# A delta rule's four chunks in one stage, bias rows computed beside a projection, and convolution taps over eight chunks

**Profiler page.** The page is one execution under the profiler, slowest core; times in us unless marked ns, Lnnn a source line. Parts: engine busy times, 40 slices in busy tenths (PEclk is TensorE's granted clock), DMA queues, the critical chain, the costliest instruction groups (busy, mean ns, idle before and its releaser), DMA issues. The chain is left out here.

```text
span 4168.0 us, 66811 instructions
## 1 busy us (share of the span) xinstructions
PE 3871.9 (93%) x25800; PEld 3432.0 (82%) x25800; DVE 2506.2 (60%) x3711; ACT 1628.9 (39%) x2067; POOL 81.7 (2%) x117
## 2 busy tenths in 40 slices
PE   8989789989889999999999999898998779999999
PEld 8975589987568888888888888797998669898889
DVE  5589655458955656556565655543695545565454
ACT  4214334341344545444454444433343114343353
POOL 0002000000000000000000000000000000000000
PEclk9999999999999999999999999998998889999999
DMA  6443244343466566565665655454332005443335
GB/s 220 152 144 132 88 160 165 127 142 120 168 212 212 183 212 208 187 212 183 213 201 188 212 188 192 135 181 172 112 128 80 2 2 178 158 143 126 119 120 166
DMA packets 183419, 650.30 MB, mean 156 GB/s; under 512 B 24904, under 2 KB 27464, under 8 KB 180944
## 3 DMA queue, kind: packets, MB, share of 16 engines
q1 hardware_dynamic: 180960, 625.64, 45.4%
q0 software_dynamic: 2016, 19.92, 1.3%
q10 hardware_dynamic: 144, 0.52, 0.0%
HBM read 622.93 MB, written 23.09 MB: 155 GB/s over the span
## 5 line engine op out<-in xcount | busy, mean ns | idle before, releaser
L2592 DVE TENSOR_TENSOR dense_weights_trailing<-weight_ring,dense_weights_leading 128x1024 fp32r<-128x1024 f32 x512 | 624.0, 1224 | 562.6 <-ACT dense_weights_leading L2556 561.8
L420 DVE TENSOR_TENSOR held_trailing<-weight_ring,held_leading 128x1024 fp32r<-128x1024 f32 x440 | 537.4, 1227 | 500.3 <-ACT held_leading L415 497.8
L2556 ACT ACTIVATE dense_weights_leading<-weight_ring 128x1024 fp32r<-128x1024 f32 x512 | 538.5, 1058 | 685.0 <-PE dense_down L2546 351.3
L415 ACT ACTIVATE held_leading<-weight_ring 128x1024 fp32r<-128x1024 f32 x440 | 464.5, 1058 | 789.1 <-PE lin_in_acc L548 245.8
L2524 PE MATMUL dense_up<-pe_parts,dense_weights_leading 128*128 128x512 f32 x2048 | 722.3, 400 | 24.3 <-DVE dense_weights_trailing L2592 17.6
L2546 PE MATMUL dense_down<-dense_weights_leading,dense_act_parts 128*128 128x512 f32 x2048 | 630.9, 389 | 0.0
L2524 PE MATMUL dense_up<-pe_parts,dense_weights_trailing 128*128 128x256 f32 x2048 | 554.0, 281 | 2.0 <-issue 2.0
L2524 PEld LDWEIGHTS dense_up<-pe_parts,dense_weights_leading 128*128 128x128 f32 x2048 | 378.7, 188 | 120.7 <-issue 25.1
L2546 PEld LDWEIGHTS dense_down<-dense_weights_leading,dense_act_parts 128*128 128x128 f32 x2048 | 384.5, 188 | 79.5
L2546 PE MATMUL dense_down<-dense_weights_trailing,dense_act_parts 128*128 128x512 f32 x1024 | 398.5, 389 | 0.0
L2524 PEld LDWEIGHTS dense_up<-pe_parts,dense_weights_trailing 128*128 128x128 f32 x2048 | 387.5, 189 | 10.1
(11 more groups left out here) (721 smaller groups left out, 6581.0 us busy)
## 6 DMA issues: line engine op xcount, KB each, us to landing
weight_ring<-in_w_experts SPq DMA_DIRECT2D x512, 512.0 KB, 4.2
weight_ring<-in_w_in SPq DMA_DIRECT2D x176, 512.0 KB, 3.3
weight_ring<-in_w_out SPq DMA_DIRECT2D x112, 512.0 KB, 4.3
weight_ring<-in_w_att SPq DMA_DIRECT2D x64, 512.0 KB, 3.3
weight_ring<-in_w_gate SPq DMA_DIRECT2D x40, 512.0 KB, 3.3
weight_ring<-in_w_key SPq DMA_DIRECT2D x32, 512.0 KB, 3.2
weight_ring<-in_w_value SPq DMA_DIRECT2D x32, 512.0 KB, 3.3
weight_ring<-in_w_query SPq DMA_DIRECT2D x32, 512.0 KB, 3.6
```

The source lines that it names most:

```text
L415: self.nc.scalar.activation(leading, x, ACT.Copy).then_inc(self.led, 1)
L420: return self.nc.vector.tensor_tensor(trailing, x, leading.bitcast(F32), ALU.subtract)
L2556: nc.scalar.activation(ring.leading[:, b], ring.ring[:, b], ACT.Copy).then_inc(split_led, 1)
L2592: v.tensor_tensor(ring.trailing[:, b], ring.ring[:, b], ring.leading[:, b].bitcast(F32), ALU.subtract).then_inc(ring.split, 1)
```

**Timings so far.**

| | us |
|---|---|
| median of 3 runs (4173.77 to 4180.54) | 4178.24 |
| the profiled execution | 4169.69 |
| its span in the profile | 4168.0 |
| PE busy | 3871.9 (93%) |
| DVE busy | 2506.2 (60%) |
| ACT busy | 1628.9 (39%) |

**Task.**

```python
def gated_delta_chunked(q, k, v, g, beta):
    ...
    g = jnp.cumsum(g, axis=-1)
    decay = jnp.where(lower_incl, jnp.exp(jnp.where(lower_incl, diff, 0.0)), 0.0)
    m = jnp.where(strict, jnp.einsum('bhncd,bhnsd->bhncs', k_beta, k) * decay, 0.0)
    t_inv = lax.linalg.triangular_solve(eye + m, ..., lower=True, unit_diagonal=True)
    u = t_inv @ (v * beta[..., None])
    w = t_inv @ (k_beta * jnp.exp(g)[..., None])
    a_intra = jnp.where(lower_incl, jnp.einsum('bhncd,bhnsd->bhncs', q, k) * decay, 0.0)
    def step(state, inp):
        v_new = u_c - jnp.einsum('bhcd,bhde->bhce', w_c, state)
        o = jnp.einsum('bhcd,bhde->bhce', q_d, state) + jnp.einsum('bhcs,bhse->bhce', a_c, v_new)
        state = state * jnp.exp(gl)[..., None, None] + jnp.einsum('bhcd,bhce->bhde', k_d, v_new)
```

**Change tried.** The delta rule becomes one stage, `delta_items`. The four chunks come in the order forward 0, backward 1, forward 1, backward 0, so that the first two start fresh and the last two continue them; m_t, a_t, qd and the state are kept twice. While chunk n is inverted, the engines take turns, between the groups of a level, of the tail of chunk n-1 and the prologue of chunk n+1. PE has a turn after the first transposes and after each join and each halving, 12 in all, DVE 12, ACT 7. The big products go by turns into two halves of a PSUM tensor; a product may be written when the one two before it has been taken. The scaling of vb and kb moves from DVE to ACT, one activation for each head; the copies of w and v_new move to ACT in two groups. The exponential eg and qd are made for second chunks only. y is written in place of m_t.

The bias rows and the weight become `BiasRowsBeside`, turns beside the projection att2, the store issued by ACT. In the convolution a tap runs over all 8 chunks, without a loop, and each operation waits for its own predecessor, eight back.

```diff
+                begun = chain.n
+                for tap in range(CONV_WIDTH):
+                    for c in range(chunks):
+                        here, seen = out[:, c:c + 1], mixed[:, c:c + 1, tap:tap + SEQ]
+                        w = weights[:, c * CONV_WIDTH + tap:c * CONV_WIDTH + tap + 1]
+                        if tap == 0:
+                            ins = nc.vector.tensor_scalar(here, seen, w, bias[:, c:c + 1], ALU.mult, ALU.add)
+                        else:
+                            dve.wait_ge(step, begun + (tap - 1) * chunks + c + 1)
+                            ins = nc.vector.scalar_tensor_tensor(out=here, in0=seen, scalar=w, in1=here,
+                                                                 op0=ALU.mult, op1=ALU.add)
+                        ins.then_inc(step, 1)
...
-def write_bias_rows(k, scratch):
...
+class BiasRowsBeside:
...
+    def on_tensor(self, pe):
+        yield from idle(12)
+        pe.wait_ge(self.here, 16)
+        self.k.nc.tensor.matmul(self.banks[0:8, 0], self.table[:], self.k.const("onehot")[0:BUCKETS],
+                                start=True, stop=True).then_inc(self.made, 1)
+        yield
+    def on_scalar(self, act):
+        yield from idle(16)
+        act.wait_ge(self.copied, 1)
+        act.dma_start(self.scratch, self.rows[:]).then_inc(self.stored, 16)
+        yield
+        act.wait_ge(self.dotted, 1)
+        self.k.nc.scalar.activation(self.dots[:], self.dots[:], ACT.Exp).then_inc(self.raised, 1)
+        yield from idle(16)
...
+        yield from idle(13)
+        dve.wait_ge(self.made, 1)
+        v.tensor_copy(self.rows[:], self.banks[0:8, 0]).then_inc(self.copied, 1)
+        yield
...
+def delta_items(k, q, kk, k_tok, v_tok, beta, log_decay, out, spare):
...
+    fresh = lambda n: n < 2
...
+    tail_jobs = lambda n: [(n, j) for j in (("v", "o", "s") if fresh(n) else ("w", "v", "o"))]
+    fills = prologue_jobs(0)
+    for n in range(4):
+        fills += (tail_jobs(n - 1) if n > 0 else []) + (prologue_jobs(n + 1) if n < 3 else [])
+    fills += tail_jobs(3)
+    at = {job: f for f, job in enumerate(fills)}
+    nth = lambda n, job: n - 1 if job == "w" else n + 1
     with Stage(nc, "delta") as s:
-        gc, ec, kc, el, bc = (s.sb(n, [P, H]) for n in ("gc", "ec", "kc", "el", "bc"))
...
+        big = s.ps("big", [P, 2, H, P])
...
+        def wait_taken(eng, n, job):
+            eng.wait_ge(taken[job], nth(n, job) * (2 if job in ("w", "v") else 1))
+        def filled(eng, n, job, g=1):
+            eng.wait_ge(made[job], 2 * (nth(n, job) - 1) + (g + 1))
+            return big[:, at[n, job] % 2]
...
+                    f = at[n, job]
+                    if f >= 2:
+                        wait_taken(pe, *fills[f - 2])
+                    return big[:, f % 2]
+                def prologue(n):
+                    cols, toks, t = cols_of(n), toks_of(n), items[n][1]
+                    ps = claim(n, "rows")
                     for g in range(2):
-                        pe.wait_ge(folded, i * 2 + (g + 3))
                         for h in heads_of(g):
...
+                def tail(n):
+                    p, own = n % 2, state[items[n][0]]
+                    y = m_t[p]
+                    if not fresh(n):
+                        ps = claim(n, "w")
+                        pe.wait_ge(kb_made, n + 1)
+                        pe.wait_ge(level_in, 2 * (n + 1))
+                        for g in range(2):
+                            for h in heads_of(g):
+                                mm = nc.tensor.matmul(ps[:, h], kb[p][:, h], y[:, h], start=True, stop=True)
+                            mm.then_inc(made["w"], 1)
...
+                    ps = claim(n, "v")
...
+                    if not fresh(n):
+                        wait_taken(pe, n - 2, "s")
+                    for g in range(2):
+                        if not fresh(n):
+                            pe.wait_ge(taken["w"], 2 * (n - 2) + (g + 1))
+                        for h in heads_of(g):
+                            mm = nc.tensor.matmul(ps[:, h], y[:, h], vb[p][:, h], start=True, stop=fresh(n))
+                            if not fresh(n):
+                                mm = nc.tensor.matmul(ps[:, h], w_t[:, h], own[:, h], start=False, stop=True)
+                        mm.then_inc(made["v"], 1)
+                    yield
+                    ps = claim(n, "o")
+                    wait_taken(pe, n, "kq")
+                    if not fresh(n):
+                        pe.wait_ge(scaled, n - 1)
+                    for g in range(2):
+                        pe.wait_ge(taken["v"], 2 * n + (g + 1))
...
+                def beside(n):
+                    yield from tail(n - 1) if n > 0 else idle(3)
+                    if n < 3:
+                        yield from prologue(n + 1)
...
+                for _ in prologue(0):
+                    pass
+                for n in range(4):
+                    turns = beside(n)
+                    for g in range(2):
+                        pe.wait_ge(folded, FOLDS * n + (g + 1))
+                        for h in heads_of(g):
+                            for rows in (lower, upper):
+                                mm = nc.tensor.matmul(ab[rows, g, 1, h % (H // 2)], b_c[rows, h], k.const("ident")[rows, rows],
+                                                      start=True, stop=True)
+                        mm.then_inc(turned, 1)
+                    next(turns, None)
+                    for i in range(LEVELS - 1):
+                        join(n, i)
+                        next(turns, None)
+                        halve(n, i)
+                        if i < LEVELS - 2:
+                            next(turns, None)
+                    for _ in turns:
+                        pass
+                for _ in tail(3):
+                    pass
             @block.scalar
             def _(act):
...
+                def scale_heads(to, src, by, heads):
+                    for h in heads:
+                        ins = nc.scalar.activation(to[:, h], src[:, h * P:(h + 1) * P], ACT.Copy, scale=by[:, h:h + 1])
+                    return ins
+                def prologue(n):
+                    p, t = n % 2, items[n][1]
+                    if not fresh(n):
+                        ps = filled(act, n, "rows")
+                        if n == 3:
...
+                    yield
+                    if fresh(n):
+                        act.wait_ge(decayed, n + 1)
+                    else:
+                        act.wait_ge(based, n - 1)
+                        filled(act, n - 2, "s")
+                    by = kc[:, p] if fresh(n) else bc[:, p]
...
+                        yield
                     for g in range(2):
-                        act.wait_ge(joined, i * 2 + (g + 1))
-                        nc.scalar.activation(group(z_c, g), group(ps_a, g)[:, :, 0:HALF], ACT.Copy).then_inc(zed, 1)
-                for g in range(2):
-                    act.wait_ge(joined, (LEVELS - 2) * 2 + (g + 1))
-                    nc.scalar.activation(group(z_c, g)[made_at], group(ps_a, g)[made_at, :, 0:HALF], ACT.Copy).then_inc(zed, 1)
+                        ps = filled(act, n, "v", g)
+                        nc.scalar.activation(group(v_new, g), group(ps, g), ACT.Copy).then_inc(taken["v"], 1)
+                    yield
...
+                        nc.scalar.activation(m_c[rows], m_t[n % 2][rows, :, rows], ACT.Copy).then_inc(compacted, 1)
+                    next(turns, None)
+                    for i in range(LEVELS - 1):
+                        rows = made_at if i == LEVELS - 2 else slice(0, P)
+                        for g in range(2):
+                            act.wait_ge(joined, JOINS * n + 2 * i + (g + 1))
+                            nc.scalar.activation(group(z_c, g)[rows], ab[rows, g, 0], ACT.Copy).then_inc(zed, 1)
+                        next(turns, None)
+                    for _ in turns:
...
+                def prologue(n):
+                    p, cols, toks = n % 2, cols_of(n), toks_of(n)
+                    last = P - 1 if items[n][0] == 0 else 0
+                    ps = filled(dve, n, "rows")
+                    if not fresh(n):
+                        dve.wait_ge(eged, n - 1)
+                    for h in heads_of(0):
+                        v.tensor_scalar(dt[:, h], ps[:, h], gc[:, n, h:h + 1], 0.0, ALU.subtract, ALU.min)
+                    yield
+                    for h in heads_of(1):
+                        ins = v.tensor_scalar(dt[:, h], ps[:, h], gc[:, n, h:h + 1], 0.0, ALU.subtract, ALU.min)
+                    if fresh(n):
+                        ins = tt(kc[:, p], ps[:, :, last:last + 1].rearrange("p h a -> p (h a)"), gc[:, n], ALU.subtract)
+                    ins.then_inc(taken["rows"], 1)
+                    yield
+                    dve.wait_ge(decayed, n + 1)
+                    shaped = counted(tt(dt[:], dt[:], over_heads(mask_of("upto", n)), ALU.mult))
...
```

(100 more changed lines are left out.)

376 lines of the change are left out of this document (157 added, 219 removed).

**Outcome.** The edit saved 1.5% of the run time.

The changed kernel takes **4114.3 us** (median of 4 runs, 4113.2 to 4122.9), the kernel before beside it 4179.4 (4173.8 to 4181.7): a ratio of 0.9847, 95% interval 0.9834 to 0.9860, 1.5% faster. Forecast were 4107 and a range of 4092 to 4134. The profiled execution took 4114.66 us (span 4113.0), that of before 4169.69: 55.0 less where 71.0 were forecast.

What follows compares the result with a forecast made beforehand. PE, busy 93% of the span, bounds the kernel, so only waits could go: delta rule 59.4, bias rows 7.4 and convolution 4.2 make 71.0 us less than the median 4178.2, hence 4107 us, range 4092 to 4134.

Steps and rivals of the forecast that it cites:

- a filled level: Delta rule: an inversion level with two fills on PE would take 4.6 to 5.0 us; over 6 us would prove it wrong.
- a change of form: Delta rule: PE switching between 64x64 tiles and the full array costs 0.08 us, 60 changes, 4.8 us.
- Convolution: Taps over 8 chunks: DVE done near 272, but ACT's last eviction ends the stage; 4.2 us less.
- Bias rows: Bias rows and lambda moved beside att2: 8.30 us removed between dv2 and in2, 0.9 added to att2; 7.4 us less.
- Waits of the fills: Delta rule: each fill waits until the fill two before is taken; costed at nothing.
- ACT's scaled activations: Delta rule: vb and kb scaling on ACT, 0.29 us per activation, 2.3 us for eight.
- Prologue 0: Delta rule, work before the first inversion: 13.0 us instead of 16.8.
- Inversions: Delta rule, inversions with fills: 29.0 plus 1.3 for the first, 33.5 each for the next two, 31.4 for the last.
- Tail 3: Delta rule, the last chunk's tail, left bare: five sets 9.3, DVE addition 1.22, latencies 0.4; 10.9 us.
- with gaps of some 2 us I expect full clock, -1.9: Delta rule: the opening two steps of an inversion, at half clock before, would run at full clock, saving 1.9 us.
- rival B: Delta rule: a full drain at each change of form, 9.9 us for 4.8, about 4112; chance 0.08.
- A set of eight: Delta rule: a set of 8 full matmuls on PE takes about 1.87 us to the next set.

Runs made afterwards that it cites:

- ends: kq_rows plus small dummy 64x64 matmuls on PE in the waits of each inversion's last level and before the last tail: 4104.6 us, ratio 0.9825, stage 155.43.
- flip: The changed kernel plus one 64x64 matmul inside each half set of the prologues of chunks 1 to 3: four inversions and tail 167.29 us for 156.73.
- kq_rows: kq plus the fill rows of chunk 1 made before inversion 0, not in its turn 4: 4107.5 us, ratio 0.9832, stage 159.97.
- pe_more: The changed kernel with 48 more matmuls on PE in the prologues of chunks 1 to 3: four inversions and tail 167.16 us for 156.73.
- warm: The changed kernel with nine dummy 128x128 matmuls on PE in each of the three hand-overs between inversions: 4114.6 us, ratio 0.9852.
- kq: The changed kernel with the kq fill of chunks 1 to 3 moved into the hand-overs and DVE's a_t moved later: 4108.1 us, ratio 0.9835, stage 160.23.

**Why the prediction was right, and where it was not.**

The sign, the mechanism and the range were right: **work put between levels is paid in full on PE, and what goes away is the waiting.** Four of the signs that it named were missed: the stage took 170.0 us (150 to 165), a filled level 5.27 (4.6 to 5.0), a change of form 0.17 (0.1), and the clock did not hold 1.00. The profiled execution fell 16.0 us short of the 71.0. 12.6 of them are the delta stage. 4.2 are the dense experts' stage, which nothing touched and which took that much longer in the profile after (the convolution's 0.6 and roundings go the other way); I put it down to scatter, as the median (65.1 less) suffers less from it.

Point by point:
- Convolution: forecast 4.2, measured 4.8 in the trace. PE and ACT became the end, as written.
- Bias rows: forecast 7.4, measured 7.3, with the 0.9 of att2 as worked out.
- Waits of the fills (cost nothing): right. PE's rows in filled levels have no idle time.
- ACT's scaled activations: 0.29 forecast; eight take 2.43, 0.30 each; the hand-over behind kb's half took the 1.3 forecast.
- Prologue 0: 13.0 forecast; opening mask at 3209.95, 14.6. The set rows ran at half clock.
- Inversions: 29.0 + 1.3, 33.5, 33.5, 31.4 forecast, the 4.8 for changes of form apart. From opening mask to opening mask, and to the last tail's first matmul at 3353.49: 31.9, 38.8, 38.2 and 34.6. Tail 3: 10.9 forecast, 11.9 measured (to 3365.36).

**The step that failed most is the clock: "with gaps of some 2 us I expect full clock, -1.9".** I had read the earlier trace rows as a matter of a long gap: 0.50 because PE idled through 3216 to 3221. The trace of before doesn't bear that out: the clock was at 0.50 before that gap began, and fell while PE was busy, behind an earlier wait of 3.87 us that ended at 3212.93:

```profile
3214.00:3215.00 1.00, 1.00 (x9) 1.00 (x8) 0.96 (x2) 0.00 (x0) 0.00 (x0) 0.70 0.00 0
3215.00:3216.00 1.00, 0.40 (x2) 0.11 (x1) 0.72 (x2) 0.46 (x1) 0.00 (x0) 0.50 0.00 0
```

In the changed kernel it fell at each hand-over, 0.4 us into a gap of 2.26 at the first, and ahead of the last tail in a gap of 0.61. Against their full-clock times the first sets of the hand-overs lost 2.3, 1.6 and 2.9 us (turned 1.90, 1.71 and 1.90 for 1.08; v 3.43 and 2.91 for 1.98, w 3.71 for 1.98; a join 1.42 for 1.08), w of the last tail 1.4, rows of prologue 0 1.5 (3.36 for 1.86; in the kernel before this set ran at 1.00): **9.7 us**. The ends kernel ran its stage at 1.00 throughout.

**The other mis-sized term is the change of form**: 60 x 0.08 = 4.8, measured 60 x 0.175 = 10.5 (flip says 0.19), 5.7 us. That is rival B, whose mechanism held, at the upper bound that I had worked out from the end of a matmul (0.165). The earlier trace rows showed a change from the full array to 64x128; the ones here, to 64x64 and back, cost twice that. By the rule of the Trainium skill (TensorEngine Tiling (Array Packing), Key Properties) that a change of tiling mode drains TensorE, this trace agrees, with 0.17 to 0.19 us a change. It was a mistake to weigh it by the nearest row alone.

Something came back: 9.7 + 5.7 = 15.4 for a miss of 12.6. A set of eight in a stream takes 1.79 and not the 1.87 that I had taken, 32 sets of it 2.6 us. That closes the sum to within 0.2.

What stays open is why the same instructions meet the higher or the lower level from run to run. The stage's first piece is the same code in all ten rows (kq_rows and ends only put the fill rows behind it on PE) and took 13.1 to 13.3 us in eight, 11.7 in two (pe_more and ends), with the granted clock at 0.62 to 0.70 over its first 3 us in the eight and 1.00 in the two. No experiment here tells it apart. The Trainium skill (TensorE: Matmul & The Clock Gate, What's actually happening) says that the monitor behind the clock runs freely and doesn't restart with a kernel, so that the same kernel can meet it at another phase; these two levels of one piece agree with that and don't prove it. The same holds of what share of the 9.7 us is due to the hand-overs' gaps and what to the moment: warm filled all three and lost the clock at two. And the ends kernel's clean stage is one profile's; its dummies may do less in another.

**What to carry to other kernels.**

When stages are merged to fill waits, price the filler on the engine that becomes full with its changes of form (0.17 to 0.19 us each between 64x64 and the whole array), and check whether a filler of that price covers a wait worth as much. Then look for the gaps that remain and put real work there first (kq in the hand-over: 9.8 us, of which up to 2.7 are the clock that one trace met). Clock can be lost beside such gaps; the short ones just ahead may count with them, which these runs suggest and don't show. Measure such edits by their own stage in the trace when the whole scatters by more than they are worth.

**What the runs showed of the hardware.**

- A change of form between 64x64 tiles and the whole array costs 0.17 to 0.19 us (a level of 5.27 us with four changes; 0.44 us for one small matmul with two), twice the 0.08 of the earlier trace rows.
- The granted clock fell to 1.2 GHz (0.50) 0.4 us into a gap of 2.26 us that followed the gaps of a last level, and within one of 0.61 us; at two of three places it fell even with the gap filled (warm, 0.51). In the one trace where the last level's gaps were filled too (PE busy 2.82 of 3 us, ends) it stayed at 2.4 GHz (1.00).
- The same code with the same gaps (PE busy 1.53 of 3 us, kq_rows) was followed by 1.00 at one place and by 0.63 at another, so these gaps alone don't decide.
- One and the same piece of code took 11.67 or 13.29 us by the clock it met, and the whole stage repeated to 0.01 us (170.02 and 170.01) where the clock fell in the same places.
